# Copies of the old caches: issued by ScalarE in projection and prompt attention, or by GpSimd in the feed-forward stage

## The chip, the cores and the metric

The kernel runs on one core of a Trainium2 chip. A core has TensorE (matmuls, PE in the profile), VectorE (DVE), ScalarE (ACT), GpSimd (POOL) and SyncE (SP), and 16 DMA engines that all of their transfers share. The metric is the time of one execution on the device in microseconds, lower is better.

## What is computed

One inference step of a one-layer decoder, all in float32: 2048 prompt tokens and 8 sequences of 4 sample tokens, with a cache of 2048 old keys and values for each of the 8.

```python
h = rms_norm(x, norm1_g) * (1.0 + scale1) + shift1
zcols = h @ w_in                      # q | k | v | u
q, k = rms_norm(q, q_gain), rms_norm(k, k_gain)
o_att, k_keep, v_keep = attend(q, k, v)      # three dilated windows
y_ssm, h_last = s5_mixer(u, ...)             # state space
x1 = x + gate1 * (concat(norm(o_att), norm(y_ssm)) @ w_out)
h2 = rms_norm(x1, norm2_g) * (1.0 + scale2) + shift2
y = x1 + gate2 * ((silu(h2 @ w_gate) * (h2 @ w_up)) @ w_down)
# for the samples:
k_all = concatenate([cache_k, k], axis=1)
return o, k_all[:, t:], v_all[:, t:]         # the caches, moved on by t = 4 rows
```

The last line is what the change is about: two outputs, `k_sample` and `v_sample`, are 8 caches of keys and 8 of values, each without its first 4 rows and with 4 new ones behind. Nothing else in the kernel reads these two outputs. So there are 16 large copies from DRAM to DRAM (2044 rows of 512 floats, 4088 KB each) and 16 small ones (4 rows, 8 KB).

## The kernel before

The work runs in stages, one after the other on TensorE, which is busy nearly throughout.

**Projection** (`front_stage`, to about 475 us in the span). 17 tiles of 128 tokens, 16 of the prompt and one of samples. A tile's product has four slices of 512 columns; ScalarE, VectorE and GpSimd finish one tile while TensorE is in the next. ScalarE does in each tile n: the square of q and k (L863; it waits until q and k of the tile before are stored, since the buffer is one), the transposed tile's copy, a square root, then `norm(n + 2)` (L805 to L809), then v and u out of PSUM. VectorE scales q and k (L1222), and GpSimd multiplies the gain on (`gained`, L1256), after which SyncE stores them. In between, up to tile 4, TensorE multiplies weights of the modulation (`pair`, L930) that SyncE loads into one buffer (`load_pair`, L676): a load waits until the pair before is used. From tile 6 GpSimd also builds 16 tables for the state-space stage (`table`, L1290 to L1298); they have one buffer, and each waits for the store of the one before. `gained` of the next tile stands behind them in GpSimd's order.

**State space**, then **prompt attention** (about 595 to 900 us). Attention has 48 blocks, each in two half steps; loop index i counts half steps on every engine, which work some steps apart. VectorE takes maxima (L487), ScalarE exponentials (L444) and half of the transposed blocks (L437), TensorE the products. A block's result goes through `o`, a ring of four buffers: VectorE writes it (L493), GpSimd stores it (L305), and four blocks later the maxima of a block may write that buffer only when its store has landed (`o_stored`).

**Sample attention, merge**, then the **feed-forward stage** (from about 1300 us), four blocks b of 512 tokens (FB = 4), products of gate and up by a scheme of seven products for a block of weights, and after b = 1 and b = 3 a down stage of seven products (p) over pieces. SyncE loads everything in one written order: raw weight blocks into a ring of eight buffers (`load_raw`: factors L2621, weights L2629, pieces L2632 and L2638), input blocks (`load_x_part`, L2645 and L2648; in the down stage after b = 1 all of them stand between the first and the second piece of p = 1), and stores. ScalarE rounds a raw block (L3011), VectorE takes the rest (L3099), then TensorE multiplies (L2874; down stage L2916).

GpSimd does little here: it makes four differences in two of the blocks (`xn_sum`, L2810), and it issues the copies of the caches. `move(i)` is the large copy (L2802) and the small one (L2803) of cache i. It is called after fixed points of the products: in blocks 1, 2 and 3 at n = 2, 5 and 8, five times in the first down stage and twice in the second.

Of the kernel before, what the change touches and what calls it, by code (L numbers as in the profile page):

```python
# [13 lines left out]
NB, TS = 8, 4  # L14
# [157 lines left out]
def attention_parts(nc, t, const, P, M, sig, sample):  # L172
# [262 lines left out]
    def act_part(act):  # L435
        def move(dst, src):
            return act.activation(dst, src, ACT.Copy)  # L437

        def exps(i):
            n, quad = divmod(i, 2)  # L440
            w = 2 * QB if has_prev(n) else QB
            act.wait_ge(masked, i + 1)
            for hd in range(4 * quad, 4 * quad + 4):
                e = act.activation(pr[:, n % 2, hd, 0:w], pr[:, n % 2, hd, 0:w], ACT.Exp, scale=-1.0, bias=o[:, n % ORING, AW + hd:AW + hd + 1],  # L444
                                   accum_out=o[:, n % ORING, AW + HEADS + hd:AW + HEADS + hd + 1])
            e.then_inc(exped, 1)

        def oT_out(n):
            act.wait_ge(valued, 2 * n + 2)
            if n >= 2:  # L450
                act.wait_ge(oT_back, n - 1)
            act.activation(oT[:, n % 2].rearrange("p j n -> p (j n)"), o_ps[n % 2][:, :], ACT.Copy).then_inc(oT_sb, 1)

        turned_out(act, move, ("k", 0))
        for i in range(HALVES + 4):
            n, quad = divmod(i, 2)
            if quad == 0 and n + 1 < BLOCKS:
                turned_out(act, move, ("k", n + 1))
            if 0 <= i - 1 < HALVES:
                exps(i - 1)  # L460
            if 0 <= i - 2 < HALVES:
                for u in units(i - 2):
                    if by_act(u):
                        turned_out(act, move, u)
            if quad == 0 and i >= 4:
                oT_out((i - 4) // 2)

    def dve_part(dve):
        def move(dst, src):
# [57 lines left out]

def bc(ap, shape):
    return ap.broadcast_to(shape)


def front_stage(nc, t, const, keep):
# [21 lines left out]
    with ExitStack() as ctx:  # L554
# [224 lines left out]
        def _(act):  # L779
# [74 lines left out]
            for n in range(T):  # L854
# [14 lines left out]
                    turned_weights(n - 1)  # L869
                if n + 2 < LAST:  # L870
                    norm(n + 2)
                if n < LAST:
                    out_v(n)
                    out_u(n)
                else:
                    out_u(n)
                    act.wait_ge(keep["u0_loaded"], 16 * (HALF + 1))
                    for half in range(HALF):
                        last = act.activation(ug[0][:, half].rearrange("p g s c -> p s g c"), u0[:, half].rearrange("p s (g c) -> p s g c", g=GB), ACT.Copy)
                    last.then_inc(keep["grouped"], 1)  # L880
                    act.wait_ge(d_zt, 16 * UNITS)
                    for j, name in enumerate(("state_ssm_re", "state_ssm_im", "state_ssm_im", "state_ssm_re")):
                        act.dma_start(hin[:, :, j, :], t[name].rearrange("b g n -> (b g) n").rearrange("(r p) n -> p r n", p=128)).then_inc(keep["hin_loaded"], 16)
                    out_v(n)
# [1587 lines left out]
def ffn_parts(nc, t, const, P, M, sig):  # L2472
# [46 lines left out]
    def down_end(r, p, j):  # L2519
        return (len(GROUPS) + 3) * (PRODUCTS * r + p + 1) + j - 3  # L2520
# [61 lines left out]
    with ExitStack() as banks:  # L2582
# [5 lines left out]
    d_x, d_y, s_stored = P.sem2("f_dres"), P.sem2("f_dy"), P.sem2("f_s_stored")  # L2588
    (w_hi, w_lo, w_sum, x_hi_made, x_lo_made, x_summed, made, copied, added_up, silued, product, down, y_read, added) = (P.sem("f_" + v) for v in (
        "w_hi", "w_lo", "w_sum", "x_hi", "x_lo", "x_sum", "made", "copied", "added_up", "silued", "product", "down", "y_read", "added"))  # L2590
    fold_made, in_parts, sample_made = (P.sem("f_" + v) for v in ("fold_made", "in_parts", "sample_made"))
    staged, down_copied, t_summed = (P.sem("f_" + v) for v in ("staged", "down_copied", "t_summed"))
    wq_loaded, t_stored, d_ws = P.sem2("f_wq_loaded"), P.sem2("f_t_stored"), P.sem2("f_d_ws")
    d_m = const["windows_moved"]
    h2_stored, x1_stored = const["h2_stored"], sig["c_d1"]
# [63 lines left out]
    def sp_part(sp):  # L2659
# [64 lines left out]
        def main():  # L2724
# [3 lines left out]
            for i in range(RAW, len(raw_list)):  # L2728
# [43 lines left out]
                else:  # L2772
# [7 lines left out]
                    if p == 1 and k == 0:  # L2780
# [3 lines left out]
                        else:  # L2784
                            load_modulation(sp, t, gate2[1][96:128, :], 5, d_g, True)
                            sp.dma_start(ys[96:128, :], t["x1"][SEQ:ROWS, :]).then_inc(d_g, 16)
            sp.wait_ge(sample_made, 4)
            sp.dma_start(t["y_sample"][:, :], ys[96:128, :]).then_inc(d_out, 16)
            for j in range(4):
                sp.wait_ge(added, y_added(ROUNDS - 1, C12, j))  # L2790
# [4 lines left out]
        return {"load_raw": lambda r: load_raw(sp, r), "first_rows": first_rows, "main": main}  # L2795

    def pool_part(pool):
        moves = [(src, new, out, s) for src, new, out in (("cache_k", "k_new", "k_sample"), ("cache_v", "v_new", "v_sample")) for s in range(NB)]

        def move(i):  # L2800
            src, new, out, s = moves[i]
            pool.dma_start(t[out][s, 0:PAST - TS, :], t[src][s, TS:PAST, :]).then_inc(d_m, 16)  # L2802
            pool.dma_start(t[out][s, PAST - TS:PAST, :], t[new][s * TS:(s + 1) * TS, :]).then_inc(d_m, 16)  # L2803

        def xn_sum(b, i):
            out, left, right = ((T1, T1, T2), (T2, B22, T1), (T4, T4, T2), (T3, B22, T3))[i]
            for x in {0: (T1, T2), 1: (B22,), 2: (T4,), 3: (T3,)}[i]:
                x_landed(pool, b, x)
            pool.wait_ge(x_summed, 4 * b + i)
            pool.tensor_tensor(xn[:, out], xn[:, left], xn[:, right], ALU.subtract).then_inc(x_summed, 1)  # L2810

        all_stored(pool, h2_stored)
        all_stored(pool, x1_stored)
        moved = 0
        for b in range(FB):
            for n in range(NPAIRS):
                if b % 2 == 0 and 6 <= n < 10:
                    pool.wait_ge(product, 4 * (b * NPAIRS + n))
                    xn_sum(b + 1, n - 6)
                if b and n in (2, 5, 8):  # L2820
                    pool.wait_ge(product, 4 * (b * NPAIRS + n))
                    move(moved)
                    moved += 1
            if b % 2:
                for p in range(5 if b == 1 else 2):
                    pool.wait_ge(down, down_end(b // 2, p, 3))
                    move(moved)
                    moved += 1
        pool.wait_ge(d_m, 16 * 4 * NB)
        for x in range(2):  # L2830
            pool.wait_ge(d_y[x], 64 * ROUNDS - (32 if x == Y_BUF[C12] else 0))

    def pe_part(pe, merge):
        def bank_ready(*user):
# [16 lines left out]
                r, role, j = at  # L2851
                pe.wait_ge(y_read, y_tile(r, {"A": C21, "E": C11, "D": C12}[role], j) + 1)
            elif kind == "fold":
                pe.wait_ge(sample_made, 2 * at[0] + 1)
            else:
                pe.wait_ge(copied, 6 * FB * NPAIRS + 1)

# [240 lines left out]
    def dve_part(dve):  # L3098
# [138 lines left out]
        def sample_y(h):  # L3237
# [1 line left out]
            dve.wait_ge(in_parts, DEPTH + h + 1)  # L3239
            dve.wait_ge(d_g, 48)  # L3240
            dve.tensor_tensor(tmp_s[96:128, cols], ps[down_bank(ROUNDS - 1, "E", h)][96:128, :], gate2[1][96:128, cols], ALU.mult).then_inc(sample_made, 1)
            dve.wait_ge(sample_made, 2 * h + 1)
            dve.tensor_tensor(ys[96:128, cols], ys[96:128, cols], tmp_s[96:128, cols], ALU.add).then_inc(sample_made, 1)

        def main(merge):
# [192 lines left out]
def build(nc, t):  # L3438
# [6 lines left out]
    with ExitStack() as ctx:  # L3445
# [5 lines left out]
        const.update(ahead_at=at - 2 * A_IN * AW * 4, a_q=M.at("a_q", [128, A_IN, AW], at - 2 * A_IN * AW * 4), a_k=M.at("a_k", [128, A_IN, AW], at - A_IN * AW * 4),  # L3451
                     q_loaded=[P.sem(f"q_loaded{x}") for x in range(A_IN)], k_loaded=[P.sem(f"k_loaded{x}") for x in range(A_IN)],
                     y_stored=P.sem("y_stored"), tails_stored=P.sem("tails_stored"))
        const.update(o_stored=P.sem2("o_stored"), h2_stored=P.sem2("h2_stored"), windows_moved=P.sem("windows_moved"),
                     **{"pool_" + v: P.sem("pool_" + v) for v in ("bias", "gain", "octet", "zero", "table", "att")})
        with ExitStack() as front:
            F = Pool_(nc, front)
# [41 lines left out]
```

## Time and profile before

| | |
|---|---|
| median of 3 runs | 2709.84 us (2709.68 to 2721.04) |
| profiled execution, its own time | 2720.2 us |
| its span, first to last instruction | 2718.1 us |
| TensorE matmul busy | 2575.1 us, 95% of the span |
| VectorE, ScalarE, GpSimd busy | 1832.6, 1286.5, 379.3 us |
| mean granted TensorE clock | 0.973 of full speed |
| moved by DMA | 658.51 MB, mean 242 GB/s |

Busy times are sums over instructions; a wait is the idle time just before an instruction, with what ended it behind an arrow. A DMA's time to landing runs from its issue to the count on its semaphore. Lines such as L2802 are lines of the kernel before.

### The profile page before, as it was taken

What the parts mean: (1) busy time and instruction counts of PE and PEld (TensorE: products, weight loads), DVE (VectorE), ACT (ScalarE), POOL (GpSimd) and SP (SyncE); (2) the same over time, 40 slices, a digit from 0 to 9 for tenths busy, and PEclk for the clock granted to TensorE, in tenths of its full rate; (3) what the DMA queues carried; (4) which work ended last, traced back from release to release, by engine and by line L of the source; (5) the groups of instructions that cost most, each with busy time, mean ns of one, the idle gap of its engine ahead of it and who ended that gap; (6) DMA issues with size and microseconds to landing.
All of it is one profiled execution on the core that took longest, in us unless ns stands there. A gap on an engine that the chain in (4) does not pass through costs nothing.

```text
span 2718.1 us, 46863 instructions
## 1 busy us (share of the span) xinstructions
PE 2575.1 (95%) x17757; PEld 2219.4 (82%) x17757; DVE 1832.6 (67%) x3584; ACT 1286.5 (47%) x2509; POOL 379.3 (14%) x525
## 2 busy tenths in 40 slices
PE   5999999999999999998899898969999999999998
PEld 3678887777787778787899898967889999998787
DVE  6657886567767458677779776746576667666546
ACT  4221221237889556665445554424444456454343
POOL 2107787430001000000001000000000010000000
PEclk8999999999999999999899999989999999999999
DMA  9663334753433986454798799999989988999874
GB/s 333 204 192 115 127 117 139 275 188 115 126 119 117 369 318 213 140 159 155 229 283 248 241 318 354 362 352 323 354 275 294 314 276 272 341 319 311 296 252 157
DMA packets 420425, 658.51 MB, mean 242 GB/s; under 512 B 38977, under 2 KB 266049, under 8 KB 410210
## 3 DMA queue, kind: packets, MB, share of 16 engines
q1 hardware_dynamic: 397224, 538.56, 59.5%
q0 software_dynamic: 12368, 100.36, 10.8%
q10 hardware_dynamic: 10610, 16.60, 1.8%
q8 instruction: 142, 2.33, 0.4%
q14 instruction: 81, 0.66, 0.1%
HBM read 499.66 MB, written 222.34 MB: 266 GB/s over the span
## 4 chain that ended last, share of the span: by engine, by line
PE 65%; DMA 4%; SPq 3%; ACT 3%; DVE 2%; issue 1%; DVEq 0%; ACTq 0%
PE f_ps L2874 28%; PE f_ps L2916 14%; PE c_ps_w L2165 6%; PE a_s_ps L377 3%; PE a_o_ps L406 2%; PE a_t_ps L388 2%; PE c_ps_glu L2140 2%; PE b_ps_t L1787 1%; DMA scratch_aF<-f_stage 1%; ACT a_probs L444 1%; PE a_o_ps L414 1%; DMA raw<-in_w_up_dram 1%; SPq L2645 1%; DMA f_raw<-in_w_up_dram 1%; PE b_ps_s L1799 1%
## 5 line engine op out<-in xcount | busy, mean ns | idle before, releaser
L2874 PE MATMUL f_ps<-f_x,f_ws 128*128 128x256 f32 (+1 forms) x7392 | 911.5, 286 | 54.5 <-ACT f_us L3028 26.2
L2874 PEld LDWEIGHTS f_ps<-f_x,f_ws 128*128 128x128 f32 x7392 | 907.4, 192 | 64.9 <-issue 64.7
L2916 PE MATMUL f_ps<-f_ws 128*128 128x512 f32 x1848 | 425.6, 392 | 27.1 <-DVE f_ws L3099 23.7
L2916 PEld LDWEIGHTS f_ps<-f_ws 128*128 128x128 f32 x1848 | 349.9, 190 | 103.4 <-DVE f_ws L3099 24.1
L3099 DVE TENSOR_TENSOR f_ws<-f_raw,f_ws 128x1024 fp32r<-128x1024 f32 x223 | 276.1, 1242 | 215.1 <-ACT f_ws L3011 214.8
L3099 DVE TENSOR_TENSOR f_ws<-raw,f_ws 128x1024 fp32r<-128x1024 f32 x228 | 283.6, 1248 | 176.0 <-ACT f_ws L3011 175.2
L946 PE MATMUL p_out_ps<-p_w,p_hT 128*128 128x512 f32 x1620 | 379.7, 392 | 1.1 <-DVE p_qk L1222 1.1
L3011 ACT ACTIVATE f_ws<-f_raw 128x1024 fp32r<-128x1024 f32 x223 | 234.9, 1058 | 276.0 <-PE f_ps L2874 116.2
L946 PEld LDWEIGHTS p_out_ps<-p_w,p_hT 128*128 128x128 f32 x1620 | 300.9, 188 | 73.0 <-issue 11.6
L3011 ACT ACTIVATE f_ws<-raw 128x1024 fp32r<-128x1024 f32 x228 | 240.1, 1057 | 239.3 <-PE f_ps L2874 115.5
L3028 ACT ACTIVATE f_us<-f_ps 128x256 f32<-128x256 f32 (+1 forms) x264 | 100.8, 385 | 152.3 <-PE f_ps L2874 148.7
L444 ACT ACTIVATE a_probs<-a_probs,a_o 128x256 f32<-128x256 f32 (+1 forms) x384 | 171.1, 451 | 1.7 <-DVE a_o L487 1.7
L487 DVE CUSTOM_DVE_ANT_0 a_probs<-a_s_ps,a_mask 128x256 f32<-128x256 f32 (+1 forms) x384 | 117.8, 364 | 59.6 <-issue 59.6
L2165 PE MATMUL c_ps_w<-c_wout_h,c_mT 128*128 128x512 f32 (+1 forms) x544 | 130.8, 397 | 1.8 <-ACT c_mT L2269 1.8
L2165 PEld LDWEIGHTS c_ps_w<-c_wout_h,c_mT 128*128 128x128 f32 (+1 forms) x544 | 98.6, 183 | 27.6 <-ACT c_mT L2269 2.3
L863 ACT ACTIVATE p_qk<-p_out_ps 128x1024 f32<-128x1024 f32 (+1 forms) x17 | 17.4, 1024 | 171.7 <-PE p_out_ps L946 171.7
L406 PE MATMUL a_o_ps<-a_probsT,a_v 128*64 128x128 f32 x1200 | 86.7, 281 | 0.2 <-DVE a_probsT L470 0.2
L388 PE MATMUL a_t_ps<-ident,a_probs 128*128 128x128 f32 x600 | 83.9, 277 | 0.3 <-DVE a_probsT L470 0.3
L1216 DVE TENSOR_REDUCE p_hss<-p_qk 128x16 f32<-128x1024 f32 (+1 forms) x17 | 20.7, 1219 | 87.4 <-ACT p_qk L863 87.2
L377 PE MATMUL a_s_ps<-a_kW,a_qT 64*128 64x256 f32 (+1 forms) x512 | 77.6, 422 | 0.0
L406 PEld LDWEIGHTS a_o_ps<-a_probsT,a_v 128*64 128x64 f32 x1200 | 63.5, 136 | 16.3 <-issue 15.8
L3040 ACT ACTIVATE f_sl<-f_sl 128x256 f32<-128x256 f32 (+1 forms) x132 | 54.2, 411 | 45.3 <-DVE f_sl L3170 44.9
(375 smaller groups left out, 3403.7 us busy)
## 6 DMA issues: line engine op xcount, KB each, us to landing
scratch_aF<-f_stage SPq DMA_DIRECT2D x44, 896.0 KB, 7.8
f_raw<-scratch_wS SPq DMA_DIRECT2D x138, 256.0 KB, 4.8
out_dram<-in_cache_k_dram POOLq DMA_DIRECT2D x8, 4088.0 KB, 14.9
out_dram<-in_cache_v_dram POOLq DMA_DIRECT2D x8, 4088.0 KB, 14.7
raw<-scratch_wS SPq DMA_DIRECT2D x126, 256.0 KB, 4.7
f_wq<-in_w_down_dram SPq DMA_DIRECT2D x22, 1024.0 KB, 10.5
raw<-scratch_aF SPq DMA_DIRECT2D x79, 256.0 KB, 6.2
f_raw<-scratch_aF SPq DMA_DIRECT2D x75, 256.0 KB, 6.3
```

Of the source, the lines that this page charges most:

```text
L377: mm = pe.matmul(bank[:, at:at + blocks * QB], turned_q, keys(kW, half, pair, n, blocks), start=True, stop=True)
L388: mm = pe.transpose(bank[:, c * QB:(c + 1) * QB], pr[:, n % 2, hd, b * QB:(b + 1) * QB], ident[:, :])
L406: mm = pe.matmul(o_ps[n % 2][e * HD:(e + 1) * HD, pair * QB:(pair + 1) * QB], v[:, (n - (blocks - 1 - b)) % 4, hd * HD:(hd + 1) * HD], prT ...
L444: e = act.activation(pr[:, n % 2, hd, 0:w], pr[:, n % 2, hd, 0:w], ACT.Exp, scale=-1.0, bias=o[:, n % ORING, AW + hd:AW + hd + 1], accum_o ...
L487: mx = dve.tensor_tensor_reduce(pr[:, n % 2, hd, 0:w], s_ps[quad][hd % 2][:, at:at + w], mask[n // BLOCKS][:, 2 * QB - w:], -SCALE, 3e38, ...
L946: mm = pe.matmul(out, hT[:, n % 2, a, k, :], w[b][k][:, c * 512:(c + 1) * 512], start=(k == 0 and i == 0), stop=(k == KT - 1 and i == 2))
L2165: mm = pe.matmul(ps_w[0:r, cols], mT[:, a, k, 0:r], w_out(b, k)[:, cols], start=(i == 0 and k == 0), stop=(i == 2 and k == KT - 1))
L2874: mm = pe.matmul(ps[bank][:, 0:w], ws[s % SLOTS][:, y, j * 512 + k * 128:j * 512 + (k + 1) * 128], x_half(b, p, z)[:, k], start=(p < 3 and ...
L2916: mm = pe.matmul(ps[bank][:, :], slot[:, y, j * 128:(j + 1) * 128], slot[:, z, 512:1024], start=(p < 3 and k == 0 and x == 0), stop=(k == ...
L3011: act.activation(ws[s % SLOTS][:, 0], src, ACT.Copy).then_inc(w_hi, 1)
L3028: act.activation(us[:, j, i, 0:w], ps[pair_bank(b, n, "A", j)][:, 0:w], ACT.Copy).then_inc(copied, 1)
L3099: sub = lambda out, x, y: dve.tensor_tensor(out, x, y, ALU.subtract)
```

## The change

Every large copy is issued by ScalarE and no longer by GpSimd. Ten of them come in projection, one in each of the tiles 4 to 13, behind `norm(n + 2)`; six come in prompt attention, at the end of half steps i = 9, 19, 29, 39, 49 and 59. They count on a semaphore of their own, for which nothing waits but GpSimd at the very end. The 16 small copies stay on GpSimd, in one run at the start of its feed-forward part. To make room for the new semaphore, two counts of the feed-forward stage (`t_summed` and `sample_made`) share one, the second with the first's final value added.

```diff
@@ prompt attention, act_part
             if quad == 0 and i >= 4:
                 oT_out((i - 4) // 2)
+            if i % 10 == 9 and i // 10 < len(CACHE_MOVES) - FRONT_MOVES:
+                move_cache(act, t, const, FRONT_MOVES + i // 10)
...
+CACHE_MOVES = [(src, out, s) for src, out in (("cache_k", "k_sample"), ("cache_v", "v_sample")) for s in range(NB)]
+FRONT_MOVES = 10
+
+
+def move_cache(eng, t, const, i):
+
+    src, out, s = CACHE_MOVES[i]
+    eng.dma_start(t[out][s, 0:PAST - TS, :], t[src][s, TS:PAST, :]).then_inc(const["caches_moved"], 16)
...
@@ front_stage, ScalarE
                 if n + 2 < LAST:
                     norm(n + 2)
+                if 4 <= n < 4 + FRONT_MOVES:
+                    move_cache(act, t, const, n - 4)
                 if n < LAST:
                     out_v(n)
...
@@ ffn_parts
+    staged, down_copied, t_summed = (P.sem("f_" + v) for v in ("staged", "down_copied", "t_and_sample"))
+    sample_made, T_SUMS = t_summed, 4 * DEPTH
...
-            sp.wait_ge(sample_made, 4)
+            sp.wait_ge(sample_made, T_SUMS + 4)
...
@@ ffn_parts, pool_part
-        def move(i):
-            src, new, out, s = moves[i]
-            pool.dma_start(t[out][s, 0:PAST - TS, :], t[src][s, TS:PAST, :]).then_inc(d_m, 16)
-            pool.dma_start(t[out][s, PAST - TS:PAST, :], t[new][s * TS:(s + 1) * TS, :]).then_inc(d_m, 16)
+        def move_tails():
+            for new, out in (("k_new", "k_sample"), ("v_new", "v_sample")):
+                for x in range(NB):
+                    pool.dma_start(t[out][x, PAST - TS:PAST, :], t[new][x * TS:(x + 1) * TS, :]).then_inc(d_m, 16)
...
-        moved = 0
-        for b in range(FB):
-            for n in range(NPAIRS):
-                if b % 2 == 0 and 6 <= n < 10:
-                    pool.wait_ge(product, 4 * (b * NPAIRS + n))
-                    xn_sum(b + 1, n - 6)
-                if b and n in (2, 5, 8):
-                    pool.wait_ge(product, 4 * (b * NPAIRS + n))
-                    move(moved)
-                    moved += 1
-            if b % 2:
-                for p in range(5 if b == 1 else 2):
-                    pool.wait_ge(down, down_end(b // 2, p, 3))
-                    move(moved)
-                    moved += 1
-        pool.wait_ge(d_m, 16 * 4 * NB)
+        move_tails()
+        for b in (0, 2):
+            for i in range(4):
+                pool.wait_ge(product, 4 * (b * NPAIRS + 6 + i))
+                xn_sum(b + 1, i)
+        pool.wait_ge(d_m, 16 * 2 * NB)
+        pool.wait_ge(const["caches_moved"], 16 * len(CACHE_MOVES))
```

## Rows read from the trace of the kernel before

**Rows 1.** The page: an engine's busy time, share of the span, instructions.

```profile
PE 2575.1 (95%) x17757; PEld 2219.4 (82%) x17757; DVE 1832.6 (67%) x3584; ACT 1286.5 (47%) x2509; POOL 379.3 (14%) x525
```

**Rows 2.** Timeline of TensorE: start, duration, instruction, idle time before it and releaser.

```profile
1670.73 0.55 PE L2874 MATMUL f_ps<-f_x,f_ws 128*128 128x256 f32 x1 [9.79 <-ACT f_us L3028]
...
1757.07 0.55 PE L2874 MATMUL f_ps<-f_x,f_ws 128*128 128x256 f32 x1 [4.79 <-ACT f_us L3028]
...
1837.87 0.77 PE L2916 MATMUL f_ps<-f_ws 128*128 128x512 f32 x1 [23.67 <-DVE f_ws L3099]
...
2103.08 0.57 PE L2874 MATMUL f_ps<-f_x,f_ws 128*128 128x272 f32 x1 [4.74 <-ACT f_us L3028]
```

**Rows 3.** The chain that ended last, 1540 to 1860 us: start, duration, what.

```profile
1646.46 22.71 DMA f_raw<-in_w_up_dram
...
1816.90 10.67 SPq L2648
```

**Rows 4.** Timeline of GpSimd: three of its 16 issues of large copies.

```profile
1650.70 0.52 POOL L2802 DMA_DIRECT2D out_dram<-in_cache_k_dram  x1 [60.45 <-DVE f_stage L3187]
...
1814.50 0.51 POOL L2802 DMA_DIRECT2D out_dram<-in_cache_k_dram  x1 [91.33 <-PE f_ps L2916]
...
2065.10 0.50 POOL L2802 DMA_DIRECT2D out_dram<-in_cache_v_dram  x1 [104.01 <-DVE f_as L3189]
```

**Rows 5.** DMA issues: count, KB each, median us from issue to landing.

```profile
out_dram<-in_cache_k_dram POOLq DMA_DIRECT2D x8, 4088.0 KB, 14.9
...
f_raw<-in_w_up_dram SPq DMA_DIRECT2D x69, 256.0 KB, 6.0
...
scratch_zc<-p_ring POOLq DMA_DIRECT2D x16, 512.0 KB, 3.2
```

**Rows 6.** DMA queues from 1656 to 1664 us (q0 GpSimd, q1 SyncE): packets, MB, share.

```profile
q0 software_dynamic: 48, 3.14, 109.6%
q1 hardware_dynamic: 48, 0.02, 1.1%
```

**Rows 7.** DMA queues from 1640 to 1648 us, all there were.

```profile
q1 hardware_dynamic: 2604, 2.78, 105.1%
```

**Rows 8.** Windows: stretch, length, busy time of PE, PEld, DVE, ACT, POOL, granted clock, DMA share, GB/s.

```profile
1664.50:1674.80 10.30, 4.07 (x19) 4.10 (x20) 4.38 (x7) 3.45 (x6) 0.00 (x0) 0.50 0.78 247
```

**Rows 9.** Timelines of ScalarE, SyncE and TensorE in projection, tile 4.

```profile
176.96 0.29 ACT L809 ACTIVATE p_ss<-p_ss,eps 128x1 f32<-128x1 f32 x1
...
181.13 0.80 SPq L676 DMA_DIRECT2D p_ring<-in_w_ada_dram  x2
...
187.57 1.07 PE L930 MATMUL p_psX<-p_ring,p_cT 128*32 128x512 f32 x8
```

**Rows 10.** Instructions on p_qk, 300 to 420 us: duration ns (min/median/max), first and last start.

```profile
L863 ACT ACTIVATE p_qk<-p_out_ps x5: 1024/1024/1026, 319.4 to 415.2; 128x1024 f32<-128x1024 f32 x5
```

**Rows 11.** GpSimd's waits, 300 to 470 us: for whom, us, times, longest.

```profile
POOL p_ring L1290 <- DMA scratch_zc<-p_ring: 17.5, 6, 3.5
POOL p_qk L1256 <- DVE p_qk L1222: 16.2, 2, 11.8
```

**Rows 12.** GpSimd's waits, 200 to 300 us.

```profile
POOL p_qk L1256 <- DVE p_qk L1222: 37.8, 4, 24.3
```

**Rows 13.** Timelines of ScalarE, GpSimd and VectorE in attention, i = 9 to 12, 39 to 42.

```profile
631.15 0.60 ACT L437 ACTIVATE a_probsT<-a_t_ps 128x512 f32<-128x512 f32 x1 [0.45 <-PE a_t_ps L388]
...
633.58 0.54 POOL L305 DMA_DIRECT2D scratch_o<-a_o  x1 [7.73 <-DVE a_o L493]
...
642.59 0.42 DVE L487 CUSTOM_DVE_ANT_0 a_probs<-a_s_ps,a_mask 128x256 f32<-128x256 f32 x1 [1.00 <-issue]
...
747.85 0.54 POOL L305 DMA_DIRECT2D scratch_o<-a_o  x1 [6.26 <-DVE a_o L493]
...
755.36 0.06 DVE L483 MEMSET a_gate<- 1x1 f32 x1 [1.00 <-PE a_s_ps L377]
```

**Rows 14.** ScalarE's issues of transfers in the feed-forward stage: ns (min/median/max).

```profile
L2978 ACTq DMA_DIRECT2D f_yp<-scratch_x x16: 366/455/619, 1795.3 to 2686.2; - x16
```

More of the change, by code:

```diff
@@ L2590, in ffn_parts @@
         "w_hi", "w_lo", "w_sum", "x_hi", "x_lo", "x_sum", "made", "copied", "added_up", "silued", "product", "down", "y_read", "added"))
-    fold_made, in_parts, sample_made = (P.sem("f_" + v) for v in ("fold_made", "in_parts", "sample_made"))
-    staged, down_copied, t_summed = (P.sem("f_" + v) for v in ("staged", "down_copied", "t_summed"))
+    fold_made, in_parts = P.sem("f_fold_made"), P.sem("f_in_parts")
+    staged, down_copied, t_summed = (P.sem("f_" + v) for v in ("staged", "down_copied", "t_and_sample"))
+    sample_made, T_SUMS = t_summed, 4 * DEPTH
     wq_loaded, t_stored, d_ws = P.sem2("f_wq_loaded"), P.sem2("f_t_stored"), P.sem2("f_d_ws")
@@ L2797, in pool_part @@
     def pool_part(pool):
-        moves = [(src, new, out, s) for src, new, out in (("cache_k", "k_new", "k_sample"), ("cache_v", "v_new", "v_sample")) for s in range(NB)]
-        def move(i):
-            src, new, out, s = moves[i]
-            pool.dma_start(t[out][s, 0:PAST - TS, :], t[src][s, TS:PAST, :]).then_inc(d_m, 16)
-            pool.dma_start(t[out][s, PAST - TS:PAST, :], t[new][s * TS:(s + 1) * TS, :]).then_inc(d_m, 16)
+        def move_tails():
+            for new, out in (("k_new", "k_sample"), ("v_new", "v_sample")):
+                for x in range(NB):
+                    pool.dma_start(t[out][x, PAST - TS:PAST, :], t[new][x * TS:(x + 1) * TS, :]).then_inc(d_m, 16)
         def xn_sum(b, i):
@@ L2853, in bank_ready @@
             elif kind == "fold":
-                pe.wait_ge(sample_made, 2 * at[0] + 1)
+                pe.wait_ge(sample_made, T_SUMS + 2 * at[0] + 1)
             else:
@@ L3241, in sample_y @@
             dve.tensor_tensor(tmp_s[96:128, cols], ps[down_bank(ROUNDS - 1, "E", h)][96:128, :], gate2[1][96:128, cols], ALU.mult).then_inc(sample_made, 1)
-            dve.wait_ge(sample_made, 2 * h + 1)
+            dve.wait_ge(sample_made, T_SUMS + 2 * h + 1)
             dve.tensor_tensor(ys[96:128, cols], ys[96:128, cols], tmp_s[96:128, cols], ALU.add).then_inc(sample_made, 1)
@@ L3453, in build @@
                      y_stored=P.sem("y_stored"), tails_stored=P.sem("tails_stored"))
-        const.update(o_stored=P.sem2("o_stored"), h2_stored=P.sem2("h2_stored"), windows_moved=P.sem("windows_moved"),
+        const.update(o_stored=P.sem2("o_stored"), h2_stored=P.sem2("h2_stored"), windows_moved=P.sem("windows_moved"), caches_moved=P.sem("caches_moved"),
                      **{"pool_" + v: P.sem("pool_" + v) for v in ("bias", "gain", "octet", "zero", "table", "att")})
```

## The prediction

> **What bounds the kernel now.** I read the page first. TensorE's matmuls fill 95% of the span and its two feed-forward lines head the chain that ended last [rows 1], so time can be won only where TensorE stands still or runs at its lower clock, and lost by making it do either. Then the timeline of TensorE in the feed-forward stage, where the copies are now: behind the first copy there are four waits over 4 us that a copy could have caused, of 9.79, 4.79, 23.67 and 4.74 us [rows 2]. Then the chain of waits through them: the 9.79 us end a weight load that was 22.71 us on its way, and inside the 23.67 us SyncE's queue is held 10.67 us on one issue [rows 3]. A copy had been issued just before: at 1650.70 in front of the 9.79, at 1814.50 in front of the held issue, at 2065.10 in front of the 4.74 [rows 4]. A copy takes 14.9 us from issue to landing; the same weight load usually takes 6.0 [rows 5].
>
> Why it holds others back is seen in the DMA view of eight microseconds within the copy of 1650.70: GpSimd's queue moved 48 packets of together 3.14 MB, 65 KB each, and SyncE's queue 48 packets of together 0.02 MB [rows 6]. In eight microseconds just before, the same SyncE queue moved 2604 packets [rows 7]. The engines take one packet from each queue in turn, and a packet of the copy is so long (16 engines times 8 us over 48 packets: 2.7 us) that all else all but stops. A copy of 4088 KB is 64 such packets, four for each engine: about 11 us, with start and landing 14.9. So a copy is not background traffic; it is a closed door for some 12 us, wherever it is issued.
>
> **The change part by part, the gain.** All 16 large copies leave the feed-forward stage. The waits of 9.79, 4.79 and 4.74 us go: 19.3. Of the 23.67 I take 12: the held issue (10.67) and a little for SyncE being less behind; the rest is the block of input loads that stands in SyncE's queue before the weight pieces that TensorE waits for. TensorE's clock fell after these waits: in 1664.5 to 1674.8 the granted clock was 0.50 (1.2 GHz of 2.4) with 4.07 us of matmuls in it [rows 8], 2 us lost; three such recoveries, 6 us. Gain: 19.3 + 12 + 6 = 37. Bounds: 12, if only the held issue and a little go, and 51, all 43.0 us of the waits and 8 of clock.
>
> The tails (16 copies of 8 KB, now in one run on GpSimd when the feed-forward stage starts, 0.5 us each) have nothing queued behind them but GpSimd's four differences, which wait for products much later: nothing. The semaphore that two counts now share adds a constant to the waits: nothing. On ScalarE an issue costs 0.46 us [rows 14]; in projection it stands where ScalarE waits for TensorE, nothing; in attention I count half of six, 1.4 us.
>
> **Projection.** Ten copies, one in each of tiles 4 to 13, each behind the square root that ends a norm. Tile 4: that root is at 176.96, so the door is shut from about 178.7 to 191. SyncE issues the last pair of modulation weights at 181.13, because its buffer comes free only then, and TensorE multiplies them at 187.57 [rows 9]; it will get them when the door opens and 1 MB has drained, at about 194.5. Seven microseconds of standing still, and 2 for the clock after it: 9.
>
> The others fall into a period of 23.95 us (five squares from 319.4 to 415.2, four periods [rows 10]), so half of the time the door is shut. TensorE's own inputs have more than half a period of slack. GpSimd has not: it builds 16 tables, one buffer for all, and each waits until the store of the one before has landed, 3.2 us now [rows 5]. Queued behind it on GpSimd is the gain multiply of q and k, whose store ScalarE's next square waits for, and through it TensorE. From 300 to 470 GpSimd waited 17.5 us for such stores and 16.2 us for VectorE, 11.8 of it at the start of the stretch [rows 11]: 4.4 us of slack in 170. From 200 to 300 it waited 37.8 us for VectorE, 24.3 of it before the first table [rows 12]: 13.5 of slack. About eleven stores fall among the copies; half of them meet a shut door and wait half of 12 us: 11 x 0.5 x 6 = 33. The first four tables' share, 12, is within the 13.5, and after 300 the 4.4 are slack, less what is left for a store that would land late anyway: 33 - 12 - 4.4 = 17, and 2 for TensorE's clock: 19. Bounds: 0, if every store falls into the open half, and 42, if each of the seven later ones waits 6. Projection together: 28.
>
> **Attention.** Six copies, one in every tenth half step. ScalarE issues the first behind its instruction of 631.15, at 631.75. GpSimd issues the store of a result block at 633.58, into the shut door; VectorE may write that buffer's next block at 642.59 [rows 13], and needs the store landed. With the copy landing at 631.75 + 14.9 = 646.6 the store lands no earlier than about 646.4: 3.8 us late, of which the 1.00 us that VectorE idled there anyway is free: 2.8. In the second pattern the steps are shorter: store at 747.85, next use at 755.36 [rows 13]; with the copy issued as long before the store as above (1.83 us) it lands at 760.9, 5.4 late, less 1.0: 4.4. Three of each: 21.6; ScalarE's issues 1.4; the lower clock after six short stops, where TensorE is less than the whole chain, 4. Attention: 27. Bounds: 0 if GpSimd's store (few packets for each engine) is through before the door shuts, 45 if every stop costs 5.5 and 2 for the clock. The loads of v come two blocks ahead and are late no further than this.
>
> **The sum.** 28 + 27 - 37 = +18 us. The profiled execution took 2720.2 us (span 2718.1 and 2 around it): it would take 2738. It lies 10 us above the median of the runs, 2709.84, and the waits above do not say why; I put the same difference to the median: 2728.
>
> The Trainium skill speaks against the change as such: DMA: Bandwidth & Descriptors, Issuing engines are not separate DMA queues, says that transfers from any issuing engine run on the same 16 engines and interleave, and that another issuer saves only issue time. By that rule the price of a copy moves with it, as I have it; had ScalarE's queue been a way of its own, the sum would be the gain alone, 2673. The trace agrees for GpSimd's queue against SyncE's [rows 6]; for ScalarE's no run here shows it yet.
>
> **Rivals.** (a) *The packets are cut on ScalarE's queue.* No row shows a packet of 65 KB on a queue other than GpSimd's. If the queue of ScalarE sends the same bytes in pieces of 8 KB or less, a turn lasts a third of a microsecond, small stores are through in 2 or 3 us more, and both prices vanish into slack: 2710 - 37 = 2673, faster. It decides from the packet at which a table store lands within some 6 us. For: in the window before the copy all packets of that hardware queue are small [rows 7]. Against: the same source and target are described in the same way. Chance 0.22.
> (b) *One of the two covers holds* (GpSimd's tables find the open half, or the result stores slip through): 2710 - 37 + 27 or 28, 2700. For: 13.5 us of slack and an edge of one or two microseconds in each case [rows 12, 13]. Against: 16 tries. Chance 0.16.
> (c) *The feed-forward waits are SyncE's own*, its block of loads and not the copies, and only the held issue and a little go, 12: 2710 + 55 - 12 = 2753. For: the 23.67 us hold that block. Against: the 22.71 us load [rows 3]. Chance 0.11.
> (d) My forecast, 2728, its own range 2710 to 2748: 0.51.
>
> **How the numbers follow.** A measurement of this kernel tells some 0.5%, 13.5 us, from no change: faster is below 2696, slower above 2723. Faster: 0.21 of (a) and 0.05 of (b), 0.26. Same: 0.01 of (a), 0.11 of (b), 0.13 of (d), 0.25. Slower: 0.38 of (d) and (c), 0.49. Cases of both signs hold weight, so the range goes from below (a) to just beyond (c): 2666 to 2756.
>
> **What would show it.** Right: TensorE's waits for the last modulation pair (7 us) and for VectorE's q and k in tiles 9 to 13; GpSimd's waits for its table stores grown from 20 us to about 50; VectorE late on result blocks at six places in attention; projection ending some 28 us and attention some 55 us later than now; in the feed-forward stage one wait near 12 us left of the four, DMA there lower. Wrong: table stores still landing in 3 to 6 us (a), or the four waits still there (c).

## The result, and the profile after

| | kernel before | changed kernel |
|---|---|---|
| median of 4 runs on the same chip | 2710.93 us (2709.68 to 2721.04) | 2757.32 us (2744.93 to 2759.07) |
| ratio of the runs, 95% interval | | 1.0153 (1.0114 to 1.0192) |
| profiled execution: its own time, its span | 2720.2, 2718.1 us | 2755.7, 2753.6 us |

The change makes the kernel 46 us slower, where the prediction had 18. First, where the time went: the first and last start of three lines of TensorE (count, duration min/median/max in ns, then the starts). The kernel before:

```profile
L946 PE MATMUL p_out_ps<-p_w,p_hT x1620: 387/389/504, 50.6 to 475.2; 128*128 128x512 f32 x180
...
L406 PE MATMUL a_o_ps<-a_probsT,a_v x1200: 272/273/324, 607.0 to 899.8; 128*64 128x128 f32 x172
...
L2916 PE MATMUL f_ps<-f_ws x1848: 387/389/795, 1784.1 to 2709.8; 128*128 128x512 f32 x185
```

The changed kernel (its lines stand a few numbers further down: L960 is L946 of before, L2920 is L2916):

```profile
L960 PE MATMUL p_out_ps<-p_w,p_hT x1620: 387/389/797, 50.7 to 509.6; 128*128 128x512 f32 x180
...
L406 PE MATMUL a_o_ps<-a_probsT,a_v x1200: 272/273/476, 641.8 to 980.5; 128*64 128x128 f32 x172
...
L2920 PE MATMUL f_ps<-f_ws x1848: 387/389/763, 1840.4 to 2745.3; 128*128 128x512 f32 x185
```

Projection's last product comes 34.4 us later, attention's 80.7 later, so attention lost another 46.3, and the last product of all 35.5 later: behind attention 45.2 us were won.

The waits of TensorE over 3 us behind tile 3 of projection and in attention (and two of just over 2 there), and the one left of those in [rows 2]. Timeline of TensorE in the changed kernel:

```profile
196.43 1.93 PE L944 MATMUL p_psX<-p_ring,p_cT 128*32 128x512 f32 x8 [8.01 <-DMA p_ring<-in_w_ada_dram]
...
369.61 1.04 PE L984 MATMUL p_psY<-z_cm,z_bbA 128*16 128x128 f32 x4 [8.58 <-ACT z_wT L840]
...
424.51 0.82 PE L984 MATMUL p_psY<-z_cm,z_bbA 128*16 128x128 f32 x3 [4.11 <-ACT z_wT L840]
...
471.12 1.06 PE L954 MATMUL p_hT_ps<-ident,p_h 32*128 32x32 f32 x8 [3.19 <-DVE p_h L1033]
...
684.26 0.63 PE L388 MATMUL a_t_ps<-ident,a_probs 128*128 128x128 f32 x4 [2.19 <-DVE a_probsT L472]
...
731.18 0.63 PE L388 MATMUL a_t_ps<-ident,a_probs 128*128 128x128 f32 x4 [2.72 <-DVE a_probsT L472]
...
776.65 1.12 PE L388 MATMUL a_t_ps<-ident,a_probs 128*128 128x128 f32 x4 [5.31 <-DVE a_probsT L472]
...
820.15 1.25 PE L377 MATMUL a_s_ps<-a_kW,a_qT 64*128 64x256 f32 x4 [8.09 <-DVE a_o L489]
...
860.69 1.11 PE L388 MATMUL a_t_ps<-ident,a_probs 128*128 128x128 f32 x4 [7.03 <-DVE a_probsT L472]
...
902.12 1.11 PE L388 MATMUL a_t_ps<-ident,a_probs 128*128 128x128 f32 x4 [5.58 <-DVE a_probsT L472]
...
1881.08 3.32 PE L2920 MATMUL f_ps<-f_ws 128*128 128x512 f32 x7 [10.52 <-DVE f_ws L3103]
```

Four stops in projection, one behind each of the six copies in attention, and of the four waits in the feed-forward stage only the third, 10.52 us of its 23.67. The names behind the arrows are the last link. What holds those engines is in their waits; GpSimd's and ScalarE's between 170 and 515 us, VectorE's between 629 and 985 (for whom: us, times, longest), changed kernel:

```profile
POOL p_ring L1304 <- DMA scratch_zc<-p_ring: 61.6, 11, 16.0
...
ACT p_qk L875 <- DMA out_dram<-p_qk: 95.3, 7, 22.4
...
DVE a_gate L485 <- DMA scratch_o<-a_o: 49.9, 6, 11.9
```

In the kernel before, the first of these lines was:

```profile
POOL p_ring L1290 <- DMA scratch_zc<-p_ring: 20.0, 7, 3.5
```

Table stores hold GpSimd 61.6 us (20.0 before), the store of k ends ScalarE's idle time before its square at seven tiles (95.3 us, of which a part was waiting for TensorE before), and result stores hold VectorE six times, where they held it at none before. Is the door the same on ScalarE's queue? Issues of the changed kernel (count, KB, median us to landing), to be read beside [rows 5]:

```profile
out_dram<-in_cache_k_dram ACTq DMA_DIRECT2D x8, 4088.0 KB, 16.2
out_dram<-in_cache_v_dram ACTq DMA_DIRECT2D x8, 4088.0 KB, 16.4
...
f_raw<-in_w_up_dram SPq DMA_DIRECT2D x69, 256.0 KB, 5.2
...
scratch_zc<-p_ring POOLq DMA_DIRECT2D x16, 512.0 KB, 5.1
```

and its DMA queues from 220 to 228 us, in the copy of tile 5 (q10 is ScalarE's; packets, MB, share):

```profile
q10 hardware_dynamic: 30, 1.96, 64.3%
q0 software_dynamic: 16, 0.03, 24.9%
q1 hardware_dynamic: 22, 0.05, 1.5%
```

30 packets of 65 KB, as on GpSimd's queue in [rows 6]; the same door. Last, the clock behind a stop; windows of the changed kernel, columns as in [rows 8]:

```profile
369.60:379.60 10.00, 9.99 (x35) 7.70 (x36) 6.73 (x11) 2.64 (x5) 5.58 (x5) 0.73 1.13 377
```
```profile
820.20:830.20 10.00, 9.99 (x69) 7.67 (x69) 7.29 (x31) 9.33 (x35) 1.08 (x2) 0.73 0.33 120
```

TensorE is busy without a break in both and has a granted clock of 0.73, a mix of 1.2 and 2.4 GHz. What that costs is read from the starts of the same products in both traces. Around the stop of 8.09 us, kernel before:

```profile
759.10 0.66 PE L406 MATMUL a_o_ps<-a_probsT,a_v 128*64 128x128 f32 x8
759.68 1.31 PE L377 MATMUL a_s_ps<-a_kW,a_qT 64*128 64x256 f32 x8
...
766.26 1.31 PE L377 MATMUL a_s_ps<-a_kW,a_qT 64*128 64x256 f32 x8
```

The same products in the changed kernel (the middle one is the line at 820.15 above):

```profile
811.40 0.66 PE L406 MATMUL a_o_ps<-a_probsT,a_v 128*64 128x128 f32 x8
...
828.95 1.31 PE L377 MATMUL a_s_ps<-a_kW,a_qT 64*128 64x256 f32 x8
```

TensorE is 52.3 us late before the stop, 60.5 at its end and 62.7 some 9 us further on: 10.4 us lost, 2.3 more than the stop's own 8.09. Read in this way, each of the ten stops costs 2.2 to 2.7 us more than its own length, whether it lasts 2.2 us or 8.6.

### The profile page after: what moved, and what is told of

The parts are those of the page before. It is cut to its first block, busy times and chain, and to the rows that moved or that the text cites. A ratio compares the mean times of both kernels' runs of the same rounds, so it can differ in the third digit from the quotient of the medians.

```text
span 2753.6 us, 46864 instructions
## 1 busy us (share of the span) xinstructions
PE 2590.7 (94%) x17757; PEld 2227.0 (81%) x17757; DVE 1819.5 (66%) x3584; ACT 1287.5 (47%) x2509; POOL 366.3 (13%) x509
## 4 chain that ended last, share of the span: by engine, by line
PE 64%; DMA 5%; DVE 4%; ACT 2%; issue 2%; SPq 1%; DVEq 0%; ACTq 0%
PE f_ps L2878 31%; PE f_ps L2920 14%; PE c_ps_w L2179 6%; DMA scratch_o<-a_o 3%; PE c_ps_glu L2154 2%; PE a_o_ps L406 2%; PE a_t_ps L388 1%; PE b_ps_t L1801 1%; PE a_s_ps L377 1%; PE b_ps_o L1838 1%; PE b_ps_s L1813 1%; DMA scratch_aF<-f_stage 1%; ACT a_probs L444 1%; PE a_o_ps L414 1%; PE b_ps_p L1823 1%
## 5 line engine op out<-in xcount | busy, mean ns | idle before, releaser
L2920 PE MATMUL f_ps<-f_ws 128*128 128x512 f32 x1848 | 425.2, 392 | 13.9 <-DVE f_ws L3103 10.5
L2920 PEld LDWEIGHTS f_ps<-f_ws 128*128 128x128 f32 x1848 | 349.5, 189 | 90.2 <-DVE f_ws L3103 10.9
L960 PE MATMUL p_out_ps<-p_w,p_hT 128*128 128x512 f32 x1620 | 387.3, 398 | 1.1 <-DVE p_qk L1236 1.1
L960 PEld LDWEIGHTS p_out_ps<-p_w,p_hT 128*128 128x128 f32 x1620 | 306.5, 191 | 76.4 <-issue 12.8
L2823 POOL TENSOR_TENSOR f_xn<-f_xn 128x1024 f32<-128x1024 f32 x8 | 19.2, 2404 | 838.7 <-DVE f_as L3193 672.5
L388 PEld LDWEIGHTS a_t_ps<-ident,a_probs 128*128 128x128 f32 x600 | 68.9, 146 | 38.2 <-DVE a_probsT L472 18.6
```

Source lines behind the costliest of these rows:

```text
L388: mm = pe.transpose(bank[:, c * QB:(c + 1) * QB], pr[:, n % 2, hd, b * QB:(b + 1) * QB], ident[:, :])
L960: mm = pe.matmul(out, hT[:, n % 2, a, k, :], w[b][k][:, c * 512:(c + 1) * 512], start=(k == 0 and i == 0), stop=(k == KT - 1 and i == 2))
L2920: mm = pe.matmul(ps[bank][:, :], slot[:, y, j * 128:(j + 1) * 128], slot[:, z, 512:1024], start=(p < 3 and k == 0 and x == 0), stop=(k == ...
```

## Experiments

All times are medians; the difference is to the kernel before on the same chip, because the chips differ by some microseconds. Stage ends are the last starts of projection's and attention's line, as at the head of the section above, and of the last product. Where a run issues more or fewer transfers, the count that GpSimd waits for at the very end is changed with it; the edits shown leave that out.

| run | us | to before | ratio, 95% interval | projection, attention, last |
|---|---|---|---|---|
| changed kernel | 2757.3 | +46.4 | 1.0153 (1.0114 to 1.0192) | 509.6, 980.5, 2745.3 |
| e1 no copies | 2677.3 | -37.0 | 0.9860 (0.9845 to 0.9875) | 476.6, 898.7, 2664.5 |
| e2 projection only | 2711.7 | -2.7 | 0.9989 (0.9980 to 0.9999) | 511.2, 934.7, 2700.4 |
| e3 attention only | 2725.0 | +10.7 | 1.0035 (1.0022 to 1.0048) | 476.1, 943.5, 2711.0 |
| e4 pieces of 8 KB | 2793.4 | +79.1 | 1.0289 (1.0274 to 1.0305) | 548.2, 1018.2, 2782.7 |
| e5 six result buffers | 2729.4 | +17.3 | 1.0060 (1.0045 to 1.0075) | 511.7, 955.0, 2719.6 |
| e6 tables free | 2731.8 | +19.7 | 1.0070 (1.0055 to 1.0085) | 484.9, 956.1, 2721.6 |
| e7 rows of 2 KB, two transfers | 2738.8 | +26.8 | 1.0106 (1.0086 to 1.0126) | 489.6, 960.7, 2728.0 |
| e8 rows of 2 KB, feed-forward | 2718.4 | +6.4 | 1.0023 (1.0014 to 1.0033) | 475.2, 897.4, 2706.6 |
| e9 rows of 2 KB, one transfer | 2689.5 | -25.4 | 0.9898 (0.9879 to 0.9917) | 481.9, 911.1, 2675.3 |
| e10 from tile 5 | 2750.8 | +35.9 | 1.0124 (1.0105 to 1.0144) | 503.5, 974.9, 2740.4 |
| e11 half a step earlier | 2744.9 | +31.2 | 1.0111 (1.0090 to 1.0133) | 512.1, 967.0, 2735.0 |

### What each place costs (e1, e2, e3)

```diff
@@ e1: both; e2: the one in attention; e3: the one in projection
-            if i % 10 == 9 and i // 10 < len(CACHE_MOVES) - FRONT_MOVES:
-                move_cache(act, t, const, FRONT_MOVES + i // 10)
...
-                if 4 <= n < 4 + FRONT_MOVES:
-                    move_cache(act, t, const, n - 4)
```

> All 16 large copies are left out (the first 2044 rows of each moved cache are not written); the rest is the changed kernel. Theory, that a copy is a closed door wherever it stands: projection and attention are as in the kernel before and the feed-forward stage is as in the changed kernel, 43 us shorter than before, so about 2711 - 43 = 2668 us. Rival, that part of the loss in projection and attention comes from something else in the change (the run of tails, the shared semaphore, another code layout): the run stays above 2690. Rival (c) of the prediction, that the waits in the feed-forward stage are SyncE's own: about 2699.

> Only the ten copies of projection are issued; the six of attention are left out (those outputs are not written). Theory: the price of the ten is 34 us in projection and nothing behind it, so 34 us above the run with no copies, about 2702 us, and attention as long as in the kernel before (305 us from its first to its last product). Rival, that a copy in projection also helps or hurts later stages through what is prefetched: over 45 or under 20 us above the run with no copies.

> Only the six copies of attention are issued; the ten of projection are left out. Theory: six stops of VectorE on the ring of result blocks, 45 us together, so 45 us above the run with no copies, about 2713 us, and projection ends as in the kernel before (near 475 us). Rival, that attention is slow in the changed kernel because it starts late or cold behind projection: under 25 us above the run with no copies.

Without the copies: 37.0 us faster than before, and projection and attention end as in the kernel before (476.6 and 898.7 against 475.2 and 899.8). So nothing else in the change costs anything that shows, and rival (c) falls. (About 43 us had been expected. The profiled executions show 45; the section on the prediction comes back to it.) The ten of projection cost 2711.7 - 2677.3 = 34.3 us, the six of attention 47.7. The three add up: -37.0 + 34.3 + 47.7 = +45, measured +46.4.

### Projection: the chain through the tables (e6), the first copy (e10)

```diff
@@ e6: table(v), between its views and its store; powers(1) waits for no table either
-                pool.wait_ge(d_zt, 16 * v)
-                pool.tensor_tensor(o[0], low[0], high[0], ALU.mult)
...
-                pool.wait_ge(s_tab, v + 1)
@@ e10
-                if 4 <= n < 4 + FRONT_MOVES:
-                    move_cache(act, t, const, n - 4)
+                if 5 <= n < 5 + FRONT_MOVES:
+                    move_cache(act, t, const, n - 5)
```

> The changed kernel without the arithmetic of the 16 state-space tables: GpSimd only stores the buffer 16 times at the same places in its order, and no store waits for the one before (the values of the state-space part are not the reference's; the bytes of all transfers are). Theory, the prediction's chain: the wait for a table's store holds back the gain multiply of the next tile, its store, ScalarE's square and TensorE; without it the 23 us that projection loses behind tile 4 shrink to 5 or less, and the time is 2734 to 2741 us. Rival, that the stores of q and k themselves meet the shut door, whatever GpSimd does: 15 us or more of the 23 stay, above 2749 us.

> The changed kernel with the first ten copies in tiles 5 to 14 instead of 4 to 13; 64 KB packets as in the changed kernel. Theory, that the first copy stops TensorE at the last pair of modulation weights (10 us with the clock) and that no such pair is loaded after tile 4: 10 us won, less up to 5 for a copy in tile 14, next to the first loads of the state-space stage: 2747 to 2752 us against 2757. Rival, that a copy costs some 3 us in any tile and the first is no exception: no change.

e6: projection ends 9.7 us later than before instead of 34.4; the time, 2731.8 us, is 2 us below the expected range. GpSimd's waits from 170 to 515 us have no table store left; the largest is now

```profile
POOL p_qk L1270 <- DVE p_qk L1236: 241.6, 13, 34.4
```

ScalarE's square still waits for the store of k, 68.1 us in the same stretch against 95.3, and that costs TensorE next to nothing: the stores of q and k in the door are covered, the late gain multiply is not. What is left is tile 4. One caution: e6 takes out the tables' arithmetic too, some 7 us of GpSimd for each, so it shows that the loss comes by the tables, not that it is the waits alone; for those stand the 61.6 us above. e10: TensorE no longer waits there, but projection ends only 6 us earlier, at 503.5: the copies now stand a tile later against the tables, and the stop near the end of projection grows from 3.2 to 9.1 us. The time, 2750.8 us, falls in the expected 2747 to 2752; the intervals of e10 and of the changed kernel overlap, so it is the vanished wait in the trace that shows the term, not the median.

### Attention: the ring of results (e5), the phase (e11)

```diff
@@ e5 (in part: the two new buffers lie elsewhere, and two older semaphores are used again)
-    ORING = 4
+    ORING = 6
...
-.then_inc(o_stored[n % 2], 16)
+.then_inc(o_stored[n % 4], 16)
@@ e11
-            if i % 10 == 9 and i // 10 < len(CACHE_MOVES) - FRONT_MOVES:
+            if i % 10 == 8 and i // 10 < len(CACHE_MOVES) - FRONT_MOVES:
```

> The changed kernel with a ring of six result buffers in attention instead of four (two more semaphores for their stores; copies as they are). Theory, that the six stops of attention are VectorE waiting to overwrite a result buffer whose store stands in the door: two blocks more are 13 to 16 us of slack against waits of 5 to 12 us, so the 48 us of attention all but go, and the time falls from 2757 to about 2710 to 2718 us; VectorE's waits for result stores are 0 to 5 us in all (50 in the changed kernel). Rival, that the loads of v or of the cache behind the same door are as late: some 25 us or less is won, and TensorE waits for loads of v. Rival, that it is ScalarE, held by the issue: nothing is won.

> The changed kernel with the six copies of attention one half step earlier (i = 8, 18, ... 58 instead of 9, 19, ... 59); nothing else. A half step is some 4.1 us at the first two copies and 3.3 us at the other four, 21 us together. Theory, that a stop is the copy's landing less the time at which VectorE needs the result buffer: the door opens that much earlier while the need stays, VectorE's waits fall from 50 to about 29 us, and the time from 2757 to about 2736 us. Rival, that a copy has a fixed price in attention (its 8 MB of traffic), wherever in the step it starts: within 5 us of 2757 us.

e5: VectorE waits for no result store any more, and from projection's end to attention's end the time is 18.7 us above that of before instead of 46.3. So the ring is 28 us, some 60%, and not all of it as I had expected; the rival of late loads has part of the rest. TensorE now waits for loads of v, which it had not in the changed kernel (waits from 629 to 985 us):

```profile
PE a_o_ps L408 <- DMA a_v<-out_dram: 9.8, 3, 4.9
```

They come two blocks ahead and stand behind the same door; that VectorE's longer wait covered them in the changed kernel fits, and is not shown by itself. What makes up the other 9 of the 18.7 us was not taken apart.

e11: what ended VectorE's waits before the maxima's first instruction (us, times), summed:

```profile
  DMA scratch_o<-a_o: 37.1, 6
```

49.9 before the shift, 12.8 us less. The copies did not come 21 us earlier against the stores, as I had worked out, but 12.8 as well: from a copy's issue to the next store it is 5.54 us at the first two and 4.1 to 4.3 at the next three, against 2.4 and 2.02 in the changed kernel, and 4.20 against 4.18 at the sixth, which did not move against its store at all. So a stop is the landing less the need, not a fixed price; the rival falls. The difference to before is 15.2 us smaller (46.4 - 31.2), but the intervals of the two ratios overlap, so the waits show it and not the medians.

### The length of a packet (e4, e7, e8, e9)

```diff
@@ e4
-    eng.dma_start(t[out][s, 0:PAST - TS, :], t[src][s, TS:PAST, :]).then_inc(const["caches_moved"], 16)
+    new, old = (x.rearrange("(a b r) c -> b a (r c)", b=7, r=4) for x in (t[out][s, 0:PAST - TS, :], t[src][s, TS:PAST, :]))
+    eng.dma_start(new, old).then_inc(const["caches_moved"], 16)
@@ e7 (e8: the same in the kernel before, issued by pool)
+    cut = 16 * 127
+    to, old = (x.rearrange("(a b r) c -> b a (r c)", b=16, r=1) for x in (t[out][s, 0:cut, :], t[src][s, TS:TS + cut, :]))
+    eng.dma_start(to, old).then_inc(const["caches_moved"], 16)
+    eng.dma_start(t[out][s, cut:PAST - TS, :], t[src][s, TS + cut:PAST, :]).then_inc(const["caches_moved"], 16)
@@ e9, with the tiles of e10
+    to, old = (x.rearrange("(a b) c -> b a c", b=14) for x in (t[out][s, 0:PAST - TS, :], t[src][s, TS:PAST, :]))
+    eng.dma_start(to, old).then_inc(const["caches_moved"], 16)
```

> The changed kernel with all 16 copies where they are, each cut into 511 pieces of 4 rows (8 KB) instead of 64 KB packets; the same bytes, the same points of issue. Theory, that the length of a packet shuts the door: other queues get a turn after a third of a microsecond, table stores and result stores land within some 6 us, the waits in projection and attention all but go, and the time is 2668 to 2685 us, near the run with no copies. Rival, that the bytes themselves fill the engines (4 MB each way, whatever the pieces): the waits stay, about 2750 us. In between (2700 to 2730): half a share of the engines for longer costs about as much as all of it for a short time.

> The changed kernel with each copy in rows of 2 KB, 127 for each of the 16 engines, and a rest of 12 rows (the run with 8 KB pieces had an outer size of 7, and the DMA share during its copies was 0.44, 7 of 16: the pieces went to seven engines). A packet of 64 KB takes 2.9 us, one of 2 KB at that rate 0.09 us. Theory, that the length of the turn shuts the door: stores of 2 KB rows get every second turn and take at most twice as long, the waits of projection and attention shrink to less than a third, and the time is 2680 to 2705 us. Rival, that bytes count and not turns: a copy still needs all 16 engines for 11 us, and the time stays above 2745 us.

> The kernel before (copies by GpSimd in the feed-forward stage), with each copy in rows of 2 KB, 127 for each engine, and a rest of 12 rows. Theory of the turn: the 37 us that the copies cost there shrink to less than half, 2680 to 2695 us. Rival, bytes: no change, within 5 us of the kernel before. Third, that 2032 pieces for GpSimd's queue are slow to describe: the small copies and GpSimd's differences come late, slower than before by over 10 us.

> The changed kernel with each copy as one transfer of 2 KB rows (outer size 14, so 14 of the 16 engines), without the second transfer for the rest, and the first ten copies in tiles 5 to 14 instead of 4 to 13. In the run with 2 KB rows the second transfer held ScalarE 3.4 to 7.8 us at each issue, and the result stores were no longer late. Theory, that ScalarE's held issue, the last modulation pair and nothing else were the remaining loss of that run: projection ends 5 to 10 us later than in the kernel before and attention 5 to 10 us after that, against a gain of 37 us: 2680 to 2700 us, faster than both kernels. Rival, that the one transfer of 2044 pieces holds ScalarE just the same: 2715 to 2740 us. Rival, bytes: above 2720 us with ScalarE free and the stores late again.

e4 missed all its cases: against the kernel before it is 33 us worse than the changed kernel. Mean busy share of the DMA engines in 40 slices from 236 to 262 us, in a copy of e4:

```profile
DMA  4445954444444459994555555799698995454444
```

0.4 to 0.5 for most of the copy, where 64 KB packets filled all engines (109.6% for those of GpSimd's queue in [rows 6]). The pieces were laid out with an outer size of 7, and 7 of 16 would be 0.44, so I take it that seven engines carried the copy; which engine took a packet no view shows. The Trainium skill (DMA: Bandwidth & Descriptors, Why a DMA increments its semaphore by 16 and not by 1) has it that the number of engines is the largest one up to 16 that divides the outer sizes. The share of 0.4 to 0.5 agrees with it. The store of k now took 14.8 us to land (median; 3.3 in the kernel before). e4 changed two things and says little on the packet's length; VectorE's waits for result stores did fall, from 49.9 to 10.8 us, but TensorE waited 28.4 us for loads of v instead.

e7 repairs that. Projection ends 14.4 us late instead of 34.4. GpSimd's waits for table stores fall to 39.6 us, the longest to 6.6 instead of 16.0. In attention VectorE's six waits for result stores are gone (the slowest store lands in 9.9 us; in the changed kernel it was 18.3), and still attention loses 46.5 us, in another way, so that the time misses the expected 2680 to 2705. The issue of the second transfer holds ScalarE (ns, min/median/max), and TensorE waits for ScalarE:

```profile
L544 ACTq DMA_DIRECT2D out_dram<-in_cache_v_dram x8: 3603/6232/17212, 380.0 to 863.0; - x8
```
```profile
PE a_o_ps L414 <- ACT a_oT L452: 32.6, 6, 15.3
```

Why it holds ScalarE stays open. e9 has no second transfer; an issue takes 0.83 us. Its DMA queues from 216 to 224 us, then what ended VectorE's waits before the maxima:

```profile
q10 hardware_dynamic: 891, 1.80, 58.0%
q1 hardware_dynamic: 690, 1.02, 33.8%
```
```profile
  DMA scratch_o<-a_o: 9.9, 6
```

Within the copy SyncE's queue moves 1.02 MB in 8 us instead of 0.05, VectorE waits 9.9 us instead of 49.9, projection ends 6.7 us and attention 11.3 us later than before, and the 37 us of the feed-forward stage stay won: 2689.5 us, 1% faster than the kernel before and 2.5% faster than the changed one. It is the best version here. Its fair comparison is e10, with 64 KB packets in the same tiles on the same chip: 2750.8, 61 us more. That e9 leaves two engines free is not the reason why the waits go: in e7 all 16 carry the copy, and VectorE's waits are gone too.

e8 gained nothing: 2718.4 us, 6.4 slower than before, by number between the second and the third case of the expectation. Its DMA queues from 1656 to 1664 us:

```profile
q0 software_dynamic: 563, 2.15, 85.1%
q1 hardware_dynamic: 628, 0.32, 18.6%
```

The turns are as theory has them, 563 packets against 628 (in [rows 6] 48 against 48). But GpSimd's queue sends 3.8 KB in a packet there, and the weight loads come in packets of 0.5 KB, so by bytes it is still 7 to 1, with the engines full. TensorE's waits are about as before (11.17, 4.40, 25.13 and 3.57 us). GpSimd is not held: its two issues of a copy take 1.1 and 0.5 us. So what it comes to here is the ratio of packet sizes. Whether packets below 0.5 KB would free the loads there was not tried. The Trainium skill (DMA: Bandwidth & Descriptors, Queues, rings and completion order) has it that an engine goes round the queues packet by packet. The 563 packets against 628 agree with it.

## Why the prediction came out as it did

**The door.** Right. ScalarE's queue sends the same 65 KB packets, and what is issued near a copy lands with it. The premise of rival (a) was wrong, its mechanism right: with the copies cut to 2 KB (e9) the gain is nearly all kept.

**The gain, 37.** Right. By the starts of the same products in the traces of before and of the changed kernel, the four places gave back 11.9, 6.4, 12.3 and 7.3 us, clock included: 37.9. Of the 23.67 us, 13.2 went where I took 12, and SyncE's block of loads is what was left, as forecast. The timed runs have 37.0 (e1). In the two profiled executions it is 45.2 behind attention; the other 7 us lie in small differences outside the four waits. The profiled execution of before lay 10 us above its median, that of the changed kernel 1.6 below. I had put the same 10 us to both, and that is 12 of the 29 us by which the median missed. What made that one execution longer stays open.

**Tile 4, 9.** Right: 8.0 us of waiting for the last modulation pair, 10.2 with the clock.

**The tables, 19.** The chain is right (e6); it cost 23.5. The three stops are 15.9 us where I had 17, and the clock behind them 7.3 where I had 2. That the stops come near is in part luck: GpSimd's waits for table stores grew to 61.6 us, not 50, the longest 16.0 us where I had reckoned with 6 for each. They do not spread evenly: the one of 16 us and the table behind it held back the gain multiply of tile 10 by 22 us, and TensorE's largest stop is there.

**Attention, 27.** This is the term that failed, in size: 47.7 (46.3 in the trace). The place, the six, VectorE and the ring are right. By the starts of the same products TensorE lost 4.9, 5.1, 7.5, 10.4, 9.8 and 8.2 us at the six, 45.9 together, where I had 2.8 three times and 4.4 three times, 4 of clock and 1.4 of issues. Two parts make the difference.

The larger one is the clock: the six stops themselves are 30.9 us, so 15.0 came behind them, 2.2 to 2.7 each, where I had 4 for all six. I had taken 2 us for each stop in the feed-forward stage and tile 4, and less in attention, because TensorE is less than the whole chain there. That reason did not hold: TensorE is busy for 9.99 of the 10 us behind the fourth stop, at a granted clock of 0.73.

The smaller one is the stops, 30.9 us against 21.6. A copy lands in 15.7 to 20.1 us there, and I took the 14.9 of the feed-forward stage. A result store lands 0.1 to 0.6 us behind the copy, not 0.2 ahead of it; the chain of waits around the third and the fourth copy, which land at 774.27 and 818.25:

```profile
759.94 14.93 DMA scratch_o<-a_o
```
```profile
800.15 18.29 DMA scratch_o<-a_o
```

The third copy fell on steps that are as short as those of the second pattern already. My upper bound, 45, took 5.5 us and 2 of clock for every stop; the longest stop of TensorE was 8.1 and cost 10.4, and VectorE's longest wait was 11.9. The loads of v, "late no further than this", are late too once the ring is longer (e5).

**The rest, nothing.** Right (e1).

So the direction and the places were right; of the 28 us by which +46 exceeds +18 in timed runs, 21 are attention and 6 projection. In the traces the ten stops were 54.8 us where I had 45.6, and the clock behind them 24.4 where I had 8: the lower clock is most of the miss. Rival (b) had no part in it: neither cover held. The time missed my own range, 2710 to 2748, and lies at the upper edge of the whole one, 2756 (2757.3 measured; 2751 by the ratio of the runs, on the 2709.84 that the prediction started from). The range reached so far up for rival (c) alone. As (c) fell, it is luck that the edge is near.

## What to carry to other kernels

A large copy in long packets is no background work: while it ran here, every queue got one packet in turn, and a small store took about as long as the copy. Before moving one, list every small transfer that would meet it and that something waits for, price each by the landing time at the new place and not at the old one, and add the clock behind each stop, which here cost as much behind a stop of 2.2 us as behind one of 8.6. Here it was better to cut the copy to packets about as long as those of its neighbours, with an outer size that uses most of the engines, and to issue it as one transfer (e9); next to neighbours with much shorter packets the cut gained nothing (e8).

## What the runs showed of the hardware that I had not expected

- The layout of a copy picks its engines: an outer size of 7 left the DMA share at 0.4 to 0.5 for most of a copy, and the kernel was 33 us slower than with 64 KB packets.
- A second transfer behind one of 2032 pieces held the issuing ScalarE 3.4 to 17.2 us; alone, a transfer of 2044 pieces took 0.83 us to issue. On GpSimd's queue the same pair took 1.1 and 0.5 us (e8).
- Ten stops of TensorE, 2.2 to 8.6 us long, each cost 2.2 to 2.7 us more than their length, with granted clocks of 0.72 to 0.78 in the 6 to 10 us behind the six of them that were measured so.
- Rows of 2 KB on GpSimd's queue went in packets of 3.8 KB (563 for 2.15 MB), those on ScalarE's in packets of 2.0 KB (891 for 1.80 MB).
